# Embedding tiles ahead of the last gate pair, and the statistics product in the last chunk of the next stage

### What is the reference?

```python
def ple_add(x, p, g, w_pe, w_pg):
    gate = jax.nn.sigmoid(rmsnorm(x, g) @ w_pg)
    return x + (p @ w_pe) * gate
...
    for i in range(DEPTH):                      # DEPTH = 2
        x = ffn_half(x, g[0], g[1], ffn1_wi[i], ffn1_wo[i])
        x = x + rmsnorm(mixer_i(rmsnorm(x, g[2])), g[3])
        x = ffn_half(x, g[4], g[5], ffn2_wi[i], ffn2_wo[i])
        x = ple_add(x, p[i], g[6], ple_w_pe[i], ple_w_pg[i])
```

### What does the change do?

In the embedding stages the order becomes gate0 to gate5, pe0 to pe3, gate6, gate7, pe4 to pe7, and the weight units follow that order. The unit behind the stage is split at gate6. pe0 to pe3 are added to x, squared and summed inside the embedding stage. In stage 4 the statistics job comes ahead of g0 and its product is placed at the last chunk of g0 and u0; the first hidden tile is drained before the next unit is split.

```diff
-PRE_AT = {0: 0, 4: 1}
+SUBS = 4 * DEPTH
@@ ffn (plan)
-                if j == PRE_AT.get(s):
+                if j == 0:
                     pl.add_job(f"{s}.pre")
@@ ple (plan)
-        for m in range(0, KC, 2):
-            pl.add_unit(f"{s}.gate{m}", ("ple_w_pg", layer, 0, KC, [col(m, 2)]))
-        for m in (0, 4):
+        gate = lambda m: pl.add_unit(f"{s}.gate{m}", ("ple_w_pg", layer, 0, KC, [col(m, 2)]))
+
+        def embed(m):
             pl.add_unit(f"{s}.pe{m}", ("ple_w_pe", layer, 0, PLE_K, [col(m, 4)]))
+            for n in range(m, m + 4):
+                pl.add_job(f"{s}.pe{n}", f"{s}.pe{m}")
+
+        for m in (0, 2, 4):
+            gate(m)
         first_group(s, [f"{s}.gate0", f"{s}.gate2", f"{s}.gate4"])
+        embed(0)
+        gate(6)
         pl.add_job(f"{s}.gate6")
         pl.add_job(f"{s}.gate7", f"{s}.gate6")
-        for m in range(KC):
-            pl.add_job(f"{s}.pe{m}", f"{s}.pe{m // 4 * 4}")
+        embed(4)
+        if s + 1 < SUBS:
+            pl.early[len(pl.units)] = f"{s}.gate6"
@@ ScalarE, begin_whole
                     high(s, c)
+                    if s == 0 or c >= 4:
+                        square(s, c)
                     if s == 0 and c % 2 == 0:
                         split_quarter(1, c // 2)
-                    if s and c == 4:
-                        done(f"{s - 1}.pe7")
+                if s:
+                    done(f"{s - 1}.pe7")
@@ ScalarE and VectorE, hidden
-                if s % 4 == 0 and j == 0:
+                if s == 0 and j == 0:
                     done(f"{s}.u0")
...
-                if j:
+                if s or j:
                     done(f"{s}.u{j}")
@@ ScalarE, ple
-                for m in range(KC):
+                def gate(m):
...
-                done(f"{s}.gate7")
+
+                for m in range(6):
+                    gate(m)
+                done(f"{s}.pe3")
+                done(f"{s}.gate6")
                 if s + 1 < SUBS:
+                    for c in range(4):
+                        square(s + 1, c)
+                gate(6)
+                gate(7)
+                if s + 1 < SUBS:
                     wait_job(act, f"{s}.gate7")
-                done(f"{s}.pe3")
@@ VectorE, begin_whole
-                    if s:
+                    if c >= 4 and s:
                         embedding(s - 1, c)
-                        if c < KC - 1:
-                            done(f"{s - 1}.pe{c}")
-                        if c:
-                            low(s, c - 1)
-                        if c > 1:
+                    if s == 0:
+                        low(s, c)
+                    elif c:
+                        low(s, c - 1)
+                        if c > 4:
                             add_whole(s, c - 1)
-                    else:
-                        low(s, c)
@@ VectorE, ple
+                for m in range(4):
+                    embedding(s, m)
+                done(f"{s}.pe3")
+                if s + 1 < SUBS:
+                    for c in range(1, 4):
+                        add_whole(s + 1, c)
                 for m in (6, 7):
                     scaled(sig[:, m, :], f"{s}.gate{m}")
                     done(f"{s}.gate{m}")
                 if s + 1 == SUBS:
-                    for m in range(KC):
+                    for m in range(4, KC):
                         embedding(s, m)
@@ TensorE, begin_whole
-                        before_last=pre if s == 0 else lambda: None)
+                        before_last=pre)
                 if s:
                     wait_unit(n + 1)
-                    tile(f"{s}.g1", n + 1, KC, lambda c: 2 * c * P, act_in, wait=lambda c: pre() if c == 3 else None)
+                    tile(f"{s}.g1", n + 1, KC, lambda c: 2 * c * P, act_in)
@@ TensorE, ple
+                embed = lambda m: pair(s, [f"pe{n}" for n in range(m, m + 4)], f"pe{m}", ks=PLE_K, tiles=4,
+                                       inp=parts(p_hi, p_lo))
                 begin(s, "gate0")
+                pe.wait_ge(pl_ready, s // 4 + 1)
+                embed(0)
                 pair(s, ["gate6", "gate7"], "gate6")
-                pe.wait_ge(pl_ready, s // 4 + 1)
-                for m in (0, 4):
-                    pair(s, [f"pe{n}" for n in range(m, m + 4)], f"pe{m}", ks=PLE_K, tiles=4, inp=parts(p_hi, p_lo))
+                embed(4)
```

More of the change, by code:

```diff
@@ L270 @@
 PLAN = make_plan()
-SUBS = 4 * DEPTH
 POSTS = [s for s in range(SUBS) if s % 4]
@@ L669, in high, with square @@
                     .then_inc(acth_ready, 1)
+            def square(s, c):
+                if s:
+                    act.wait_ge(ple_x, KC * (s // 4 - 1) + c + 1)
                 if c >= 3:
```

### What does the profiler show before the change?

The page is one execution under the profiler, slowest core; times in us unless marked ns, Lnnn a source line. Parts: engine busy times, 40 slices in busy tenths (PEclk is TensorE's granted clock), DMA queues, the critical chain, the costliest instruction groups (busy, mean ns, idle before and its releaser), DMA issues.

```text
span 2238.1 us, 37961 instructions
## 1 busy us (share of the span) xinstructions
PE 2153.4 (96%) x17060; PEld 2095.8 (94%) x17060; DVE 1134.4 (51%) x1534; ACT 700.5 (31%) x914; POOL 85.6 (4%) x101
## 2 busy tenths in 40 slices
PE   8999999999999999999998999999997899999998
PEld 7999999897869899999987999999897899999998
DVE  6443244755545744234567443244798664423466
ACT  4222222322233432122344222122455432212243
POOL 2000000111020000000000000000013000000000
PEclk9999999997979999999999999999999999999999
DMA  4222222232131222222212222222222222222222
GB/s 164 89 82 97 92 95 76 97 114 76 57 115 57 76 95 90 87 107 90 81 67 94 90 85 95 90 95 76 76 84 71 76 95 89 86 91 95 95 86 76
DMA packets 33489, 198.57 MB, mean 89 GB/s; under 512 B 4504, under 2 KB 4792, under 8 KB 15408
## 3 DMA queue, kind: packets, MB, share of 16 engines
q1 hardware_dynamic: 29376, 183.87, 23.3%
q0 software_dynamic: 3952, 12.28, 1.8%
HBM read 191.68 MB, written 4.46 MB: 88 GB/s over the span
## 4 chain that ended last, share of the span: by engine, by line
PE 83%; DVE 12%; ACT 2%; issue 2%; DMA 1%; SPq 0%; ACTq 0%; DVEq 0%
PE acc L1536 63%; PE acc L1639 12%; DVE w_lo L969 2%; PE acc L1575 2%; PE acc L1847 1%; PE acc L1773 1%; DVE t L1067 1%; DVE act_lo L1080 1%; DVE xsum L1089 1%; ACT w_hi L641 1%; PE acc L1610 1%; PE acc L1728 1%; PE acc L1813 1%; DVE xi L1450 1%; DVE x L1074 1%
## 5 line engine op out<-in xcount | busy, mean ns | idle before, releaser
L1536 PE MATMUL acc<-act_hi,w_hi 128*128 128x260 f32 x3072 | 620.3, 283 | 3.6 <-DVE gu L1168 3.6
L1536 PE MATMUL acc<-act_hi,w_lo 128*128 128x260 f32 x3072 | 618.7, 283 | 0.0
L1536 PE MATMUL acc<-act_lo,w_hi 128*128 128x260 f32 x3072 | 618.2, 283 | 0.0
L1536 PEld LDWEIGHTS acc<-act_hi,w_hi 128*128 128x128 f32 x3072 | 474.0, 188 | 6.3 <-DVE gu L1168 3.8
L1536 PEld LDWEIGHTS acc<-act_hi,w_lo 128*128 128x128 f32 x3072 | 473.5, 188 | 0.4
L1536 PEld LDWEIGHTS acc<-act_lo,w_hi 128*128 128x128 f32 x3072 | 472.9, 188 | 0.5
L969 DVE TENSOR_TENSOR w_lo<-raw,w_hi 128x2048 fp32r<-128x2048 f32 (+3 forms) x179 | 389.7, 2177 | 43.7 <-ACT w_hi L641 43.7
L641 ACT ACTIVATE w_hi<-raw 128x2048 fp32r<-128x2048 f32 (+3 forms) x179 | 323.7, 1808 | 281.0 <-DMA raw<-in_weights 280.9
L1168 DVE TENSOR_TENSOR gu<-acc,rs_pre 128x520 f32<-128x520 f32 x164 | 114.5, 699 | 447.7 <-PE acc L1536 447.6
L1536 PE MATMUL acc<-hid_hi,w_hi 128*128 128x260 f32 x1024 | 206.3, 283 | 0.2
L1536 PE MATMUL acc<-hid_hi,w_lo 128*128 128x260 f32 x1024 | 206.0, 282 | 0.0
(11 more groups left out here) (265 smaller groups left out, 2255.0 us busy)
## 6 DMA issues: line engine op xcount, KB each, us to landing
raw<-in_weights SPq DMA_DIRECT2D x138, 1024.0 KB, 4.8
raw<-in_weights SPq DMA_DIRECT2D x32, 896.0 KB, 4.6
ring<-in_k_pages POOLq DMA_DIRECT2D x16, 256.0 KB, 3.2
ring<-in_v_pages POOLq DMA_DIRECT2D x16, 256.0 KB, 3.2
raw<-in_weights SPq DMA_DIRECT2D x12, 256.0 KB, 6.9
x<-in_x SPq DMA_DIRECT2D x8, 260.0 KB, 7.4
out_y<-x SPq DMA_DIRECT2D x8, 260.0 KB, 2.0
raw<-in_weights SPq DMA_DIRECT2D x4, 512.0 KB, 3.4
```

The source lines that it names most:

```text
L1536: ins = nc.tensor.matmul(a[0:width, half, 0:HALF], w[slot][:, at:at + width], m[:, half * HALF:(half + 1) * HALF], start=first and n == 0, ...
```

### What were the times without the change?

| what | value |
|---|---|
| median of three, lowest to highest | 2239.72 us, 2236.7 to 2239.73 |
| the profiled execution: its own time, its span | 2239.78 us, 2238.1 us |
| TensorE matmul busy | 2153.4 us (96%) |
| VectorE, ScalarE, GpSimd busy | 1134.4 (51%), 700.5 (31%), 85.6 us (4%) |
| granted TensorE clock, mean | 0.968 |
| granted clock, 1194.2 to 1208.0 us (g0 and u0 of stage 4) | 0.82 |
| TensorE, 1186.2 to 1194.2 us | 1.75 us busy of 8.00 |

### What was predicted before the run?

The prediction took TensorE, 96% busy, to bound the kernel. Net +1 us in the first stretch and +5 in the last stage made +6 us, hence 2245.5 us, 8 times in 10 between 2240 and 2250.5.

### Faster or slower?

Change in run time: +0.35%.

The changed kernel takes 2245.19 us (median of 9, 2242.22 to 2250.15), the kernel before, run beside it, 2237.96 us (median of 9). The ratio is 1.0035 with an interval of 1.0025 to 1.0045: 0.35% slower, about 7 us. The profiled execution of the changed kernel is the slowest of its nine, 2250.15 us with a span of 2248.5; that of the kernel before has a span of 2238.1. The traces thus differ by 10.4 us, more than the medians' 7.2, and what follows splits the 10.4.

The account below looks back on a forecast made before the run.

Parts of the forecast that it names:

- The wait: Both changed embedding stages: TensorE idles for p_lo behind the first gate tiles, about 5 us in the first, 6.5 in the last.
- The clock behind the waits: Behind each TensorE wait for p_lo: a spell at the lower clock, about 2 us; only 1 counted in the last stage.
- The first hand-over, net +1: First embedding stage up to the second up tile: 5 + 2 us lost, about 6 of 9 us given back, net +1.
- The two added terms: First embedding stage, ahead of the gates: 5 us of TensorE idle for p_lo plus 2 us of lower clock.
- The last stage, put down as +5: Last embedding stage to the end: +6.5 us idle, +1 clock, -1.7 saved, put at +5 with the uncertainty of p_lo.
- the uncertainty of p_lo: Last embedding stage: allowance for p_lo's uncertain ready time, included in the +5 us; no size of its own stated.
- The total: Whole kernel: +6 us, predicted time 2245.5 us; slower by over 0.2% given 0.62.
- The other side: Embedding stages: operands ready sooner, TensorE does not wait, gains stand, about 2233 us; faster by over 0.2% given 0.12.

### Why was the prediction right, and which of its terms were off?

The main cause of the slowdown is that TensorE waits for the low part of the embedding input, p_lo: 5.65 us in the first and 6.84 us in the last embedding stage, and the lower clock behind them costs 2.9 and 2.4 us more. With only ScalarE's cast of p_hi, the high part from which p_lo is made, moved ahead of the weight casts, both waits are gone and the kernel takes 2230.16 us instead of 2245.19, ratio 0.9950 to the kernel before instead of 1.0035.

- **The wait.** The prediction said that the reordered embedding tiles need p_lo right behind the first gate tiles while ScalarE makes p_hi only behind two weight casts, one of which had become twice as large, and that TensorE would stand for about 5 and 6.5 us. Measured 5.65 and 6.84. The prediction had p_hi slip by 2.2 us; against the end of the first gate tiles it slipped by 2.1 us in the first stage and 2.5 in the last. p_lo itself took 3.5 us in both stages, where in the first stage of the kernel before it had taken 2.43: VectorE's split of the gate unit, 2.29 us long, had begun 1.0 us ahead of it. With p_hi cast early, p_lo was made while VectorE did no such split, and took 2.43 us. So 1.1 us of the first wait are p_lo's longer time, which the prediction left out. The Trainium skill, page "SBUF — State Buffer", section "SBUF: two separate sides", says that a VectorE operation with two operands in SBUF and a GpSimd operation that reads SBUF hold one shared port pair in turn, whoever starts first, for the whole instruction. The trace agrees to within 0.2 us: VectorE's split ends at 1167.53, and 2.43 us from there is 1169.96, while p_lo ended at 1169.79.
- **The clock behind the waits.** This term was too small. The prediction expected about 2 us behind each and counted only 1 in the last stage; the granted clock makes it 2.9 us (0.66 over 8.66 us) and 2.4 us (0.72 over 8.72 us). With p_hi cast early, the tiles behind the first gate tiles of the first embedding stage ran at 1.00.
- **The first hand-over, net +1.** From the end of the first gate tiles of stage 3 to that of stage 7 the profiles have +2.1 us (1047.8 against 1045.7). The two added terms make 5.65 + 2.9 = 8.5 us where the prediction had 7, so about 6.4 us came back, close to the 6 that were predicted; the missing 1 us is the clock's and the wait's size. Where the gain lies was only partly foreseen: the wait for the first hidden drain and the slow clock behind it, 3.6 + 1.7 us in the kernel before, are the larger part, and two waits for drains of embedding tiles, 1.1 us together, went too. The wait ahead of g0 fell merely from 5.8 to 5.3 us although four of the eight embedding tiles were drained early; the prediction had said about 4.5. g0 and u0 now take the accumulators of the sixth and seventh embedding tiles, and these are emptied only after the last sigmoid, the first high and low parts and the drain of the fifth: the seventh is drained at 1200.92 us, and g0 starts at 1201.03. Other runs agree: with both waits for p_lo removed it is still 5.3 us, and with only the statistics job and the first hidden drain moved in the kernel before it grew to 8.4 us.
- **The last stage, put down as +5.** Idle 6.5, clock 1 and saved 1.7 make +5.8, from which the prediction took 0.8 for the uncertainty of p_lo; measured +7.9 (36.52 against 28.66 us from the end of the first gate tiles to the end of the span). The clock term was the most mis-sized, by 1.4 us; the idle time was 0.3 us longer and the saving 0.3 us smaller, for with p_hi cast early the stage ends about 1.4 us sooner than before (27.2 against 28.7). The first gate tiles of this stage end at 2209.43 us in the kernel before, not at about 2209.2 as the prediction read. With only this stage put back into its old order, the changed kernel is even with the one before, ratio 1.0002 (0.9988 to 1.0016).
- **The total.** The mechanism was right, but that 2245.5 us came within 0.3 of the median is partly luck. The predicted step was +6 us (2245.7 from 2239.72); the medians give 2245.19 against 2237.96, a step of 7.2 us, and the start value was 1.8 us higher in the three runs known then. In the profiled executions, of which the changed kernel's is its slowest, the step was even 10.4 us.
- **The other side,** that the operands are ready sooner and the time is about 2233 us, did not come about in the changed kernel. Once p_hi was cast early, so that TensorE no longer waited, the kernel took 2230.16 us. The same early cast in the kernel before gave 2237.85 us, ratio 0.9997 (0.9981 to 1.0013): there nothing waits for p_lo, and the gain is the removal of a wait that the change had made.

### What carries over to other kernels?

When tiles are moved forward, the time at which each of their operands is ready must move with them: here the weights came in time, but p_lo, which in the old order had been ready at 1166.1 us for products that began 9.1 us later, hung on a small cast that was left behind a cast that waits for a DMA. In an engine's program, work with its operands at hand belongs in front of work that waits for a transfer, if another engine is about to need it: in the changed kernel that was worth 15 us, in the kernel before nothing that could be measured. And a wait of TensorE should be priced with the slower products behind it: here 5.65 and 6.84 us of standing cost 2.9 and 2.4 us more.

### What did the runs show of the hardware beyond what was expected?

- The longer wait did not cost more clock behind it: 2.4 us behind the wait of 6.84 us, 2.9 us behind the one of 5.65 us. In both the clock had fallen before TensorE began again: it was granted at 0.86 over the longer wait (a loss of 6.83 x 0.14 = 1.0 us) and at 0.92 over the shorter (5.64 x 0.08 = 0.5 us), so that more of the slow time fell where nothing ran. Behind the wait of 3.6 us in the kernel before, TensorE first ran some 1.3 us at full speed (0.40 us for a pair of products), and only then at 0.64; that cost 1.7 us.
- A shift of one instruction of 1.06 us in each embedding stage on ScalarE, which is 31% busy, moved the whole kernel by 15 us (2245.19 to 2230.16): 0.67% by the medians, 0.85% by the two ratios.
